# Encoder trunk on eight cores: two delta heads prepared inside the gate slabs of the input projection

### Which function is being tuned?

```python
def even_mixer(x, w_in, ...):
    z, xbc, dt_raw, qkv, gate, a_raw, b_raw = split_cols(x @ w_in, EVEN_SPLITS)      # 1024 x 1024 @ 1024 x 6720
    ...                                                                               # SSD heads: y_a = rms_norm(y * silu(z))
    qkv = silu(centred_depthwise_conv(qkv, gdn_conv_w))
    q, k, v = split_cols(qkv, (GDN_INNER, GDN_INNER, GDN_INNER))                      # 8 heads x 128
    q = l2_normalize(q) * GDN_HEAD_DIM ** -0.5
    k = l2_normalize(k)
    g = -exp(gdn_a_log) * softplus(a_raw + gdn_dt_bias)
    beta = sigmoid(b_raw)
    o = gated_delta_scan(q, k, v, g[:, :, 0], beta[:, :, 0]) + seq_flip(gated_delta_scan(seq_flip(q), ...))
    y_b = rms_norm(o, gdn_norm_w) * silu(gate)
    return concatenate([y_a, y_b]) @ w_out

def gated_delta_scan(q, k, v, g, beta):      # by chunks
    decay = masked_exp_tril(cumsum(g))
    lower = where(strict, (k * beta) @ k.T * decay, 0)
    t_inv = inverse(lower + I)                                  # substitution, row by row
    u = t_inv @ (v * beta)
    w = t_inv @ (k * beta * exp(g_cs))
    qk = q @ k.T * decay
    # then per chunk: v_new = u - w @ state; o = q_dec @ state + qk @ v_new; state = state * last + k_dec.T @ v_new
```

### Which lines change?

The first two heads (BEGUN = 2) are prepared between the groups of the gate slabs: head 0 from the second group on, head 1 from the eleventh, three slots a group, in the banks 5 to 7 of PSUM that the SSD part used. The functions of the preparation (products on TensorE, functions on ScalarE, masks on VectorE, substitution on GpSimd) leave phase_gdn and stand by themselves, with the bank as an argument and otherwise the same statements. Head 0's substitution runs on GpSimd in the front phase, which stores its inverses at its end; head 1's runs first in the delta phase. The delta phase starts at stage 2 and has 10 stages. A buffer "begun" holds the two heads' tiles; buffers of the front phase that are dead by then lie in the same memory, and waits order the reuse. The product of y with z goes from GpSimd to VectorE. The square root and reciprocal of the norms go to the front phase.

```diff
+BEGUN = 2
+HEAD_SIZE = (NT + U + 2 * NW + U) * P
+BEGUN_SIZE = BEGUN * HEAD_SIZE + 2 * B * B + 2 * B * HB
...
+class Delta:
...
+    def __init__(self, nc, A, mem):
+        self.nc, self.mem, self.ps, self.ident, self.sems = nc, mem, mem["ps"], mem["ident"], []
+        flat = mem["begun"]
+        self.khat, self.kqt, self.qk, self.nt = [], [], [], []
+        for h in range(BEGUN):
+            at = h * HEAD_SIZE
+            for ring, shape in ((self.khat, (NT,)), (self.kqt, (U,)), (self.qk, (2, NW)), (self.nt, (U,))):
+                n = math.prod(shape) * P
+                a = flat[:, at:at + n]
+                ring.append(a.rearrange("p (t i) -> p t i", i=P) if len(shape) == 1 else
+                            a.rearrange("p (d t i) -> p d t i", d=2, i=P))
+                at += n
+        at = BEGUN * HEAD_SIZE
+        self.low = flat[0:2 * ROWS, at:at + 2 * B * B].rearrange("p (q r k) -> p q r k", q=2, r=B)
+        at += 2 * B * B
+        self.inv = flat[0:2 * ROWS, at:at + 2 * B * HB].rearrange("p (q r m) -> p q r m", q=2, r=B)
+        self.rn, self.eps6 = mem["rn"], mem["eps6"]
+        self.kraw = mem["xown"][:, :].rearrange("p (t i) -> p t i", t=NT)
+        self.diagonal = mem["xown_t"][:, 0:U * B].rearrange("p (u k) -> p u k", u=U)
+        self.qhat_begun = mem["xt1"][:, 2 * D:2 * D + NW * P].rearrange("p (t i) -> p t i", t=NW)
...
+def load_kq(sp, delta, h):
+    if h >= GDN_H:
+        return
+    sp.dma_start(delta.kraw[:, :, :], delta.scr[:, :, SCR["k"] + h * P:SCR["k"] + (h + 1) * P]).then_inc(delta.s_kq, 16)
+    sp.dma_start(delta.qhat(h)[:, :, :], delta.scr[:, 0:NW, SCR["q"] + h * P:SCR["q"] + (h + 1) * P]).then_inc(delta.s_kq, 16)
...
+def prepare_products(pe, delta, h, b0):
+    r, rn_ = h % KEEP if h is not None else 0, h % NTS if h is not None else 0
+
+    def turned(g):
+        src, first, n = ((delta.khat[r], 0, 4), (delta.khat[r], 4, 4), (delta.qhat(h)[:, :, :], 0, NW))[g]
+        pe.wait_ge(delta.s_hat, h * 2 + g // 2 + 1)
+        if g == 0 and h > 0:
+            pe.wait_ge(delta.s_nf, 3 * h)
+            pe.wait_ge(delta.s_exp, NQ * h)
+        for k in range(n):
+            last = pe.transpose(delta.ps[:, b0 + g, k * P:(k + 1) * P], src[:, first + k, :], delta.ident[:, :])
+        last.then_inc(delta.s_pt, 1)
...
+    return [(0, turned, 0), (1, turned, 1), (2, turned, 2), (4, gram, 0), (5, gram, 1), (6, gram, 2),
+            (9, between, 0), (10, between, 1), (13, between, 2), (13, rows, 0), (15, rows, 1)]
...
+def prepare_functions(act, delta, h, b0):
...
+    return [(0, masks, 0), (1, turned_out, 0), (2, turned_out, 1), (3, turned_out, 2),
+            (5, masks, 1), (10, exps, 0), (11, exps, 1), (11, masks, 2),
+            (14, exps, 2), (14, diagonal_out, 0), (15, diagonal_out, 1), (16, diagonal_out, 2),
...
+def unit_length(dve, delta, h):
+
+    dve.wait_ge(delta.s_kq, h * 32 + 32)
+    for src, dst, at, n in ((delta.kraw[:, :, :], delta.khat[h % KEEP][:, :, :], 0, NT), (delta.qhat(h)[:, :, :], delta.qhat(h)[:, :, :], NT, NW)):
+        dve.tensor_tensor(dst, src, delta.rn[:, h, at:at + n].unsqueeze(2).broadcast_to([P, n, P]), ALU.mult
+                          ).then_inc(delta.s_hat, 1)
...
+def prepare_masks(dve, delta, h, b0):
...
+    return [(5, masked, 0), (6, masked, 1), (7, masked, 2),
+            (11, decayed, 0), (12, decayed, 1), (15, decayed, 2)]
...
+def substitute(pool, delta, h):
+    q = h % 2
+    one = delta.mem["ones"][0:2 * ROWS, 0:1].unsqueeze(1).broadcast_to([2 * ROWS, B, HB])
+    pool.wait_ge(delta.s_li, h * 32 + 32)
+    if h > 1:
+        pool.wait_ge(delta.s_go, (h - 1) * 32)
+    pool.tensor_tensor(delta.inv[:, q], delta.inv0[:, :, :], one, ALU.mult).then_inc(delta.s_ln, 1)
...
+def store_inverses(sp, delta, h):
+    sp.wait_ge(delta.s_ln, (h + 1) * LN)
+    sp.sem_inc(delta.s_sp, 1)
+    if h > 0:
+        sp.wait_ge(delta.s_xi, h * 16)
+        sp.sem_inc(delta.s_sp, 1)
+    for half in range(2):
+        sp.dma_start(delta.inv_d[:, :, :, half, :].rearrange("x b r m -> (x b) r m"),
+                     delta.inv[ROWS * half:ROWS * (half + 1), h % 2, :, :]).then_inc(delta.s_go, 16)
...
+        delta.inv0 = mem["xt1"][0:2 * ROWS, D + HALF:2 * D].rearrange("p (r m) -> p r m", r=B)
+        delta.tmp = mem["xt1"][0:2 * ROWS, 2 * D + NW * P:2 * D + NW * P + B * HB].rearrange("p (r m) -> p r m", r=B)
+        delta.am = mix[:, 0, D:].rearrange("p (q t i) -> p q t i", q=2, t=4)
+        delta.ed = mix[:, 1, D:].rearrange("p (q t i) -> p q t i", q=2, t=4)
...
+        FIRST_ROWS = M
+        SLOTS_A_GROUP = 3
+        FIRST_SLOT_AT = (1, 10)
+        LAST_SLOT = 24
+
+        def slots_at(t, g):
+
+            G = first_group[t.n] + g - first_group[FIRST_ROWS]
+            return [(h, SLOTS_A_GROUP * (G - G0), SLOTS_A_GROUP * (G - G0) + SLOTS_A_GROUP)
+                    for h, G0 in enumerate(FIRST_SLOT_AT) if G >= G0]
+
...
@@ -456,9 +768,20 @@
                     if j in (9, 13, 17):
                         load_window((j - 5) // 4)
                         load_rows((j - 5) // 4)
-                    if j == 20:
+                    if j == 23:
                         sp.wait_ge(s_diag, NW * QS)
+                        sp.wait_ge(s_bank6, USES * QS)
+                        load_kq(sp, delta, 0)
+                        sp.dma_start(delta.inv0, A["inv0"]).then_inc(delta.s_i0, 16)
                         sp.dma_start(wrow, A["ssd_norm_w"].partition_broadcast(P)).then_inc(s_wrow, 16)
+                    if j == 24:
+                        sp.wait_ge(delta.s_pt, 3)
+                        sp.sem_inc(delta.s_sp, 1)
+                        load_kq(sp, delta, 1)
+                    if j == 26:
+                        sp.wait_ge(delta.s_pt, 6)
+                        sp.sem_inc(delta.s_sp, 1)
+                        load_kq(sp, delta, 2)
                     load_w(j)
                     if j == 5:
                         wait_rows(sp, 1)
...
+                store_inverses(sp, delta, 0)
...
-                for s in range(QS):
-                    pool.wait_ge(s_gated, s + 1)
-                    pool.wait_ge(s_yadd, UNITS * (s + 1))
-                    out = y[:, :, quarter(s)]
-                    pool.tensor_tensor(out, out, gated[:, s % 2], ALU.mult).then_inc(s_zy, 1)
+                pool.wait_ge(delta.s_i0, 16)
+                pool.wait_ge(s_conv, M)
+                pool.wait_ge(s_mid, M)
+                pool.wait_ge(s_diag, NW * QS)
+                pool.wait_ge(s_oxe, NO * QS)
+                pool.wait_ge(s_skip, QS)
+                substitute(pool, delta, 0)
...
                                 last.then_inc(s_mm, 1)
+                products = [prepare_products(pe, delta, h, OFFS) for h in range(BEGUN)]
                 narrow_products()
...
@@ -757,6 +1085,13 @@
                             background(first_beat[t.n] + g)
                         if turning and n_groups > 1:
                             turn(m, g)
+                        if t.n == FIRST_ROWS and g == 0:
+                            pe.wait_ge(s_part, UNITS * QS)
+                            pe.wait_ge(s_taken6, USES * QS)
+                            pe.wait_ge(s_dadd, NW * QS)
+                        if t.n >= FIRST_ROWS:
+                            for h, first, last in slots_at(t, g):
+                                slots(products[h], first, last, h)
                     if n_groups == 1 and turning:
                         turn(m, 1)
                     if t.n == 2:
...
@@ -922,6 +1258,24 @@
                             background(first_beat[t.n] + g)
                         if turning and n_groups > 1:
                             rows_out(m, g)
+                        if t.n == FIRST_ROWS and g == 0:
+                            act.wait_ge(s_ssq, sum(len(x.units) for x in turns if x.squares))
+                            act.wait_ge(s_eps, 2)
+                            act.activation(delta.rn[:, :, :], mem["ssq"][:, :, :], ACT.Sqrt, bias=delta.eps6[:, 0:1]
+                                           ).then_inc(delta.s_rn, 1)
+                            act.wait_ge(s_bank6, USES * QS)
+                            act.wait_ge(s_conv, M)
+                            act.wait_ge(s_off, UNITS * QS)
+                            act.wait_ge(s_sc, NW * QS)
+                            act.wait_ge(s_yadd, UNITS * QS)
+                        if t.n >= FIRST_ROWS:
+                            for h, first, last in slots_at(t, g):
+                                if h == 1 and first == 0:
+                                    act.wait_ge(s_tr, first_unit[M])
+                                    act.wait_ge(s_xdt, NW * QS)
+                                if h == 0 and first <= LAST_SLOT - 4 < last:
+                                    wait_rows(act, M - 1)
+                                slots(functions[h], first, last, h)
                     if n_groups == 1 and turning:
                         rows_out(m, 1)
```

(176 more changed lines are left out.)

393 lines of the change are left out of this document (154 added, 239 removed).

### Where does the old version spend its time?

The page is one execution under the profiler, slowest core; times in us unless marked ns, Lnnn a source line. Parts: engine busy times, 40 slices in busy tenths (PEclk is TensorE's granted clock), DMA queues, the critical chain, the costliest instruction groups (busy, mean ns, idle before and its releaser), DMA issues. The chain is left out here.

```text
span 1654.7 us, 21020 instructions; the slowest of 8 cores (1626.5 to 1654.7 us)
## 1 busy us (share of the span) xinstructions
PE 1380.3 (83%) x7851; PEld 1194.0 (72%) x7851; DVE 780.6 (47%) x1606; ACT 626.8 (38%) x1223; POOL 603.7 (36%) x707
## 2 busy tenths in 40 slices
PE   7698888989899953577868676869999997987997
PEld 6698888989799942466767565658898986664443
DVE  3856789697887233356756343242222225141001
ACT  4544436556354533455544224232333332141000
POOL 0002326363521206877585205653555553000000
PEclk9799799999899976789989766978999998887999
DMA  7234252433304421332211105332333330862670
GB/s 224 81 97 129 67 163 77 129 102 81 96 28 134 141 59 44 59 85 53 53 36 36 22 1 192 105 137 102 128 127 128 128 127 0 272 211 102 246 261 13
DMA packets 124871, 176.93 MB, mean 107 GB/s; under 512 B 49963, under 2 KB 107979, under 8 KB 113635
## 3 DMA queue, kind: packets, MB, share of 16 engines
q1 hardware_dynamic: 78819, 153.26, 29.8%
q10 hardware_dynamic: 45952, 22.34, 4.9%
HBM read 154.17 MB, written 21.41 MB: 106 GB/s over the span
## 5 line engine op out<-in xcount | busy, mean ns | idle before, releaser
L1117 DVE SCALAR_TENSOR_TENSOR in_cacc<-in_cbuf,in_cw,in_cacc 128x128 f32<-128x128 f32 (+1 forms) x664 | 276.5, 484 | 11.8 <-ACT in_cacc L852 9.2
L110 PE MATMUL ps<-in_xh,in_wh 128*128 128x330 f32 (+3 forms) x752 | 253.5, 339 | 11.9 <-DVE in_wl L956 11.1
L111 PE MATMUL ps<-in_xl,in_wh 128*128 128x330 f32 (+3 forms) x752 | 245.0, 328 | 0.0
L112 PE MATMUL ps<-in_xh,in_wl 128*128 128x330 f32 (+3 forms) x752 | 244.5, 327 | 0.0
L2114 POOL TENSOR_TENSOR l_wl<-l_raw,l_wh 128x2048 fp32r<-128x2048 f32 x40 | 184.7, 4620 | 158.2 <-ACT l_wh L2253 158.2
L110 PEld LDWEIGHTS ps<-in_xh,in_wh 128*128 128x128 f32 (+2 forms) x752 | 144.3, 192 | 13.0 <-DVE in_wl L956 11.1
L111 PEld LDWEIGHTS ps<-in_xl,in_wh 128*128 128x128 f32 (+2 forms) x752 | 144.7, 192 | 0.8
L112 PEld LDWEIGHTS ps<-in_xh,in_wl 128*128 128x128 f32 (+2 forms) x752 | 144.1, 192 | 0.3
L2359 DVE TENSOR_TENSOR xown<-xown_t 128x384 f32<-128x384 f32 x32 | 46.6, 1455 | 195.8 <-ACT xown_t L2283 195.7
L2253 ACT ACTIVATE l_wh<-l_raw 128x2048 fp32r<-128x2048 f32 x40 | 76.4, 1910 | 106.0 <-PE ps L112 98.7
L1386 POOL TENSOR_TENSOR gd_inv<-gd_inv,gd_tmp 88x126 f32<-88x126 f32 (+22 forms) x248 | 103.4, 417 | 19.4
(11 more groups left out here) (332 smaller groups left out, 3010.3 us busy)
## 6 DMA issues: line engine op xcount, KB each, us to landing
l_raw<-arg_w SPq DMA_DIRECT2D x32, 1024.0 KB, 5.1
l_w<-arg_w SPq DMA_DIRECT2D x16, 2048.0 KB, 9.0
in_raw<-arg_w_in SPq DMA_DIRECT2D x25, 1024.0 KB, 7.8
scr<-in_tok ACTq DMA_DIRECT2D x52, 256.0 KB, 2.4
l_raw<-arg_w_out SPq DMA_DIRECT2D x8, 1024.0 KB, 7.0
xt<-rows SPq DMA_DIRECT2D x8, 768.0 KB, 10.2
xt<-scr SPq DMA_DIRECT2D x11, 512.0 KB, 6.0
mix<-arg_xt SPq DMA_DIRECT2D x8, 524.0 KB, 9.0
```

What stands on the lines that cost most here:

```text
L110: pe.matmul(out, wh, xh, start=first, stop=False)
L111: pe.matmul(out, wh, xl, start=False, stop=False)
L112: return pe.matmul(out, wl, xh, start=False, stop=last)
L1117: ins = dve.scalar_tensor_tensor(out=out, in0=src, scalar=weight(v, j), in1=out, op0=ALU.mult, op1=ALU.add)
```

### How long did it take before?

| | |
|---|---|
| time, median of 3 runs | 1671.29 us (1666.1 to 1672.92) |
| profiled execution | 1656.43 us |
| its span, slowest core | 1654.7 us (cores: 1626.5 to 1654.7) |
| PE busy | 1380.3 us, 83% |
| DVE busy | 780.6 us, 47% |
| ACT busy | 626.8 us, 38% |
| POOL busy | 603.7 us, 36% |

### What happened to the run time?

Change in run time: -0.89%.

| | before | after |
|---|---|---|
| time, median | 1672.11 us (10 runs) | 1658.48 us (10 runs) |
| ratio after to before | | 0.9911, 95% interval 0.989 to 0.9931 |
| profiled execution: span of the slowest core | 1654.7 us | 1652.6 us |

Faster by 0.9%, about 14 us, where 43 us were forecast. "The gate stretch" runs from ScalarE's first gate function to GpSimd's clearing of x, with which the delta phase begins; "the delta phase" runs from there to the start of the last product with the state.

The account below looks back on a forecast made before the run. TensorE was taken as full in the gate slabs and mostly idle in the cold start of the delta phase. 58 us saved less 17 gave 41, taken as 43: 1628 us, range 1610 to 1646.

Parts of the forecast that it names:

- the gate slabs took 48 us, not 17: Gate slabs: 14 us of moved work for two heads plus 3 us of waits, 17 us taken off the saving.
- What bounds the place: Gate slabs: TensorE full, 73.65 of 74 us; first 90 us of the delta phase: busy only 32.96 us.
- What the delta phase saves: Delta phase without stages 0 and 1: x first turned 70 us sooner, 58 us left after what is given back.
- 12 us given back later: Delta phase: third head's preparation in the open, about 8 us; second head's substitution starting some 4 us later.
- The 82: Delta phase before the change: first turning of x 82 us after its start, 673.8 less 592.
- the 12 us of the start: Delta phase start: barrier, load of the stored inverse and copy into x, some 12 us before x is first turned.
- What the moved work costs TensorE: Gate slabs: about 10 us a head at the low clock, estimated 7 at the gate slabs' clock, 14 for two.
- The 2 us that were added: Whole run: saving taken as 43 us instead of 41, since less of it is spent at the low clock.
- What the waits cost: Gate slabs: ScalarE switching between Exp and gate function (1.3 us a table load), first load and norm: 3 us.
- The way to slower that was named: Gate slabs: engine chain stalls TensorE 3 us or more in most of 17 groups, later stages 10 us: 1690 us; slower 0.03.

### Why was the prediction wrong: the gate slabs took 48 us, not 17?

The forecast was 1628 us, range 1610 to 1646; the kernel took 1658.48, against 1672.11 before. The direction was right, the gain a third of what was forecast: the stretch of the gate slabs grew by 47.9 us, of which 23.2 are work of TensorE and 24.7 idle time, and the delta phase shrank by 65.9. The main cause: where the two heads are prepared between the gate groups, TensorE stands still for 25.3 us in waits for other engines, and at the lower clock that goes with that its work takes 8.4 us longer. That the waits are the cause is shown by a kernel in which only the places of this work were shifted (both heads three groups later, the second unit length ahead of a split of weights, one group more between turning and Gram products): with the same computation the waits fell to 6.4 us, the clock rose from 0.90 to 0.98, the stretch was 24.6 us shorter, and the kernel took 1606.3 us beside 1646.54 of the kernel before on that chip, a ratio of 0.9755 instead of 0.9911. Those 40 us lie near the 43 forecast partly by luck: even there the gate stretch grew by 23.3 us and not by 17, and the delta phase gave 63.6 us and not 58.

- **What bounds the place.** The prediction read TensorE as full in the gate slabs (73.65 of 74 us busy) and as idle for most of the first 90 us of the delta phase (32.96 us busy). Both readings are right. With the places shifted, issuing the moved work twice added 13.3 us of busy time and made the stretch 8.5 us longer: about two thirds of added work lengthen it, and a third fits into gaps.
- **What the delta phase saves.** Forecast: x is first turned 12 us after the phase starts instead of 82, 12 us given back later, 58 us net. Measured: 6.7 us instead of 76.4, 4.5 us given back, the phase 65.9 us shorter. The 82 was counted from 592, while the phase of that core begins at 595.5, which makes it 78; the 12 us of the start were too many by about as much. The mechanism was right and the size 8 us too small, mainly in what was given back.
- **What the moved work costs TensorE.** Forecast 14 us at full clock. Measured 14.8 us (66.5 to 81.3) in the kernel with shifted places, at clock 0.98. In the changed kernel itself it was 23.2, and the 8.4 between them go with the lower clock. The work was sized well; that the clock would stay at that of the gate slabs (0.97) was assumed and did not hold. The 2 us that were added because less of the run would be spent at the low clock did not show either: over the whole of the profiled executions the granted clock was 0.88 after and 0.90 before (medians), and in the gate stretch it fell from 0.99 to 0.90.
- **What the waits cost: the step that failed.** "Waits for ScalarE ... and for the first load and norm I put at 3 us". Measured: 25.3 us of waits for named instructions of other engines, and 24.7 us more idle time than before. The prediction had only the busy times of VectorE and ScalarE in this place (29.81 and 35.37 us in 74) to go by, and gave no other reason for so small a term. A busy share says nothing of an engine's order of work. VectorE was still convolving until 7 us after the gate slabs began, and the first head's turning was put after the second group: TensorE waited 10.4 us. Starting both heads three groups later ended that wait and shortened the stretch by 7.7 us. The second head's unit length stood in VectorE's order behind a split that needs ScalarE's rounding, which needs TensorE to leave the slab: 5.4 us. With this unit length alone put ahead of the split, the wait was gone and the stretch 3.4 us shorter. The Gram product stood in the same group as the copy that it needs, with ScalarE's rounding of a slab (1.91 us) and a gate function ahead of that copy: 2.9 us for each head. One group more between turning and Gram products, again alone, ended these waits and shortened the stretch by 11.3 us. The page PSUM — Partial Sum Buffer of the Trainium skill says, under Engine vs sequencer instructions, that the queues of ScalarE, VectorE and GpSimd are strictly first in, first out; the trace agrees, with VectorE idle for 11.49 us ahead of that split while the unit length behind it did not need it.
- **The way to slower that was named** was this very chain, at 3 us in most of 17 groups. It was the right mechanism, with four waits of 2.9 us or more and not one in most groups, and it belonged into the sum, not into the tail.
- **The clock.** Where TensorE came out of its two longest waits, its granted clock over 20 us was 0.83 and 0.78, and 1.00 ahead of the first wait; 16 turnings of keys took 3.9 us instead of 2.1. The Trainium skill, TensorE: Matmul & The Clock Gate, Part 1, says that the gate drops to half rate (1.2 GHz of 2.4) when the engine has been idle; the trace agrees in direction: 1.00 is the full level, and 0.83 and 0.78 are means that lie between the two.

What stays open: 12.3 us of idle time are left in the gate stretch with shifted places, 8.5 more than before the change, of which 6.4 are named waits. The delta phase was 329.4 to 333.3 us in all the kernels with other places, against 327.1 in the changed one, on other chips; whether the chips or the new places did that wasn't tried. The changed kernel itself was not run on the chip of the shifted ones, so the two meet only through their ratios to the kernel before. And in the profiled execution of the changed kernel all that follows the delta phase took 12.5 us longer than in that of the kernel before (clock 0.88 against 0.91), which no run explains.

### What carries over to other kernels?

Work put between the groups of a full TensorE costs most of its own length (8.5 of 13.3 us here), plus every link of its chain that another engine's order of work holds up. Read from the timelines, not from busy shares, when each other engine reaches the place in its own order, and leave at least one group between a product and the step that it needs. Where a wait can't be avoided, count it higher than its length, since the granted clock was lower around the waits: here 25.3 us of waits came with 8.4 us of slower work.

### What did the runs show of the hardware?

Where ScalarE had work back to back, a change of its function cost 1283 ns and no more that shows. Around one of them on core 3 in the kernel after:

```profile
565.09 1.92 ACT L1118 ACTIVATE in_wh<-in_raw 128x2048 fp32r<-128x2048 f32 x1 [0.32 <-PE ps L113]
567.02 1.28 ACT L1163 ACT_TABLE_LOAD   x1
568.32 0.39 ACT L1163 ACTIVATE in_outer<-ps 128x256 f32<-128x256 f32 x1
```

The load begins 0.01 us after the function before it has ended, and the next function 0.02 us after the load. The Trainium skill, ScalarE: Activation LUTs, What ACT_TABLE_LOAD costs, adds a drain of about 1380 ns to the 1283 ns; here the load has the 1283 ns and the drain is not to be seen, so the measurement decides. Eleven such loads stand in the gate stretch of the kernel after, nine of them for the gate function and Exp (6.4 + 5.1 us). They are at most a small part of what TensorE waited for: none of its named waits is for Exp or the gate function itself, only 2.1 us are for a VectorE step that follows an Exp, and 0.4 us for a copy that follows a load and a gate function.
